# A chunked gated delta rule rewritten on 64x64 blocks, with its decay matrices prepared by GpSimd

## The chip, the cores and the metric

One NeuronCore of a Trainium2 chip runs the whole kernel in one launch. The time is the device time of that launch in microseconds (us), the median of several runs. Its engines are called here PE (TensorE), DVE (VectorE), ACT (ScalarE), POOL (GpSimd) and SP (SyncE, which issues most DMAs).

## What is computed

Two transformer layers on 512 tokens of width 1024: a layer that mixes with gated linear attention (GLA) and a gated delta rule (GDN), then one with windowed attention, each followed by a mixture of 16 experts. Only the GDN part changes. It has 4 heads of key and value width 128 and works in chunks of 64 tokens, so there are 8 chunks and 32 (chunk, head) pairs:

```python
b = jnp.cumsum(g, axis=-1)
gamma = jnp.exp(jnp.where(incl, b[..., :, None] - b[..., None, :], -jnp.inf))
k_beta = k * beta[..., None]
a_low = jnp.where(strict, jnp.einsum('bhnid,bhnjd->bhnij', k_beta, k) * gamma, 0.0)
rhs = jnp.concatenate([v * beta[..., None], k_beta * jnp.exp(b)[..., None]], axis=-1)
sol = lax.linalg.triangular_solve(eye + a_low, rhs, left_side=True, lower=True, unit_diagonal=True)
qk = jnp.einsum('bhnid,bhnjd->bhnij', q, k) * gamma
def step(state, inp):
    v_new = u_n - jnp.einsum('bhcd,bhdv->bhcv', w_n, state)
    o_n = jnp.einsum('bhcd,bhdv->bhcv', qd_n, state) + jnp.einsum('bhij,bhjv->bhiv', qk_n, v_new)
    state = d_n[..., None, None] * state + jnp.einsum('bhcd,bhcv->bhdv', ku_n, v_new)
```

q and k are normalised to length 1 per token, `incl` and `strict` are lower triangles within a chunk, and `sol` splits into u and w. The output o is RMS-normalised per head and gated.

## The kernel before

Every stage is written by hand, one instruction stream per engine, with semaphores wrapped in `Steps` objects (`S.at(t, "name")` is the value to wait for, `S.one("name")` counts it up). Nothing is scheduled by a planner: each engine does its instructions in the order in which its functions are called, and a stage ends with a drain of PE, DVE and ACT on `phase_done`.

In order: projections, GLA, GDN, output projection, experts, then layer two. The GDN stage has three parts, all in fp32.

**Preparation and inverses** (`gdn_inverses` on PE, ACT and DVE). A tile is 128 tokens, that is two chunks, and one 128x128 matrix per head holds both chunks' 64x64 triangles on its diagonal, the rest being zero. For each of four tiles DVE spreads two per-token columns into 128x512 (L2348, L2349), PE turns them into rows with two matmuls per head (L1149, L1150) and multiplies the keys with each other (L1153), DVE adds a column and a mask (L2353), ACT takes the exponential, and DVE makes the masked product (L2359) and three more passes over it (L2362, L2365, L2369). The inverse of the unit triangle is then built by five doubling levels. In a level PE multiplies a masked part by the present inverse (p, L1168), ACT copies p out of PSUM, and PE makes two products from it (y at L1173, x at L1176), which DVE subtracts from the transposed and the plain inverse (L2376, L2378) before it masks the next level (L2379). The order on PE is p of all four tiles, then y and x of each tile. Between the levels DVE does "side" units for the modulation vectors (`mix_sides`, L2090, 128x1024 each): seven here, nine before in the GLA stage. Their weights come by DMAs of SP, which keeps three in flight.

**Scan** (`gdn(t)`, four tiles). For each chunk c PE multiplies w by the state (ws, L1241), DVE subtracts (vn, L2443), PE multiplies the scaled keys by that (up, L1259), and DVE updates the state (four instructions, L2451), which the next chunk needs. Around this chain lies the next tile's preparation: decay rows (L1183, L1184), q times k (L1191), transposes of k and v (L952), the products with the inverse (L1206, L1208, `gdn_solve`), and this tile's output (L1223, L1227, `gdn_out`). ACT changes its function table between exponential and reciprocal root in each tile.

**Tail**: the last tile's norm, its transposes, and the copy of the modulation sums (`mod_sums`, L979, four 512-wide matmuls twice in the last tile and four at its end).

The code of the level on PE:

```python
for t in range(TT):
    pe.wait_ge(INV_ACT.sem, INV_ACT.at(0, f"p{l}{t}"))
    for hd in range(HEADS):
        ins = mm(bank(4 + t)[:, cols(hd)], pm[:, t, hd], xt[:, t, hd], start=True, stop=True)
```

A `mm` on fp32 gives two records of MATMUL in the profile, each with its own record of LDWEIGHTS (PEld); a transpose gives one. So "x8" is four fp32 matmuls.

Of the kernel before, what the change touches and what calls it, by code (L numbers as in the profile page):

```python
# [15 lines left out]
P = 128  # L16
# [17 lines left out]
NWORK = 18540  # L34
# [26 lines left out]
    ("tri", P), ("later", P), ("strict_bias", P), ("incl_bias", P), ("lev", 6 * P), ("in_chunk", 2 * P),  # L61
# [11 lines left out]
def constants():  # L73
    j, i = np.arange(P)[:, None], np.arange(P)[None, :]
    same = (j // CHUNK) == (i // CHUNK)
    c = {
        "ident": j == i, "tri": same & (j <= i), "later": same & (j > i),
        "strict_bias": np.where(same & (j < i), 0.0, NEG), "incl_bias": np.where(same & (j <= i), 0.0, NEG),
# [38 lines left out]
def build_block(nc, a, out):  # L117
    ctx = ExitStack()
    with ctx:
# [52 lines left out]
        def bank(b, *shape):  # L172
# [3 lines left out]
            elif len(shape) == 3:  # L176
# [84 lines left out]
        init_dve = sem("init_dve")  # L261

# [14 lines left out]
        tiles, levels = range(TT), range(1, 6)  # L277
        MAT_PE = Steps(sem("gdn_mat_pe"), [f"{n}{t}" for t in tiles for n in ("rows", "kk")] + [f"x0{t}" for t in tiles])
        MAT_ACT = Steps(sem("gdn_mat_act"), [f"{n}{t}" for n in ("exp", "x0") for t in tiles])
        MAT_DVE = Steps(sem("gdn_mat_dve"), [f"{n}{t}" for n in ("rep", "d", "at", "level0", "xt0", "level1") for t in tiles])  # L280
        INV_PE = Steps(sem("gdn_inv_pe"), [f"{n}{l}{t}" for l in levels for n in ("p", "y") for t in tiles])
        INV_ACT = Steps(sem("gdn_inv_act"), [f"p{l}{t}" for l in levels for t in tiles])
        INV_DVE = Steps(sem("gdn_inv_dve"), [f"{n}{l}{t}" for l in levels for t in tiles
                                             for n in (("xt", "x", "level") if l < 5 else ("xt", ))])

        GDP_PE = Steps(sem("gdn_prep_pe"), ["rows", "kq", "kv", "uw"])
        GDP_ACT = Steps(sem("gdn_prep_act"), ["rep", "exp", "eq", "wT", "u"])
        GDP_DVE = Steps(sem("gdn_prep_dve"), ["kb", "vb", "d", "qk", "qd", "ku"])
        GDN_DVE = Steps(sem("gdn_dve"), ["vn0", "s0", "vn1", "s1"])
        GDH_DVE = Steps(sem("gdn_norm_dve"), ["zg", "var", "n1", "n2", "n3", "rstd", "on"])  # L290
        GDN_ACT = Steps(sem("gdn_act"), ["ss", "rs"])
# [136 lines left out]
        rep = carve("work", 2, HEADS, P)  # L428
        ex = carve("work", HEADS, P)
        xt = carve("work", TT, HEADS, P)  # L430
# [4 lines left out]
        zg_b = carve("work", HEADS, P)  # L435
# [24 lines left out]
        pre = carve("work", 5, TT, HEADS)  # L460
        pexp = carve("work", 5, TT, HEADS)
# [42 lines left out]
        MOD_BANKS = [(1, 3, 6, 7), (0, 1, 2, 3)]  # L504
# [177 lines left out]
        def _(sp):  # L682
# [87 lines left out]
            sp.wait_ge(phase_done, 3)  # L770
# [70 lines left out]
        def _(pool):  # L841
# [76 lines left out]

            nc.gpsimd.dma_start(first_cols.rearrange("p n k -> p (n k)"), a["first_cols"]).then_inc(first_cols_in, 16)
# [14 lines left out]
            nc.gpsimd.memset(side_pad, 0.0).then_inc(pad_ready, 1)  # L934
            pool.wait_ge(phase_done, 3 * 2)
# [12 lines left out]
        def _(pe):  # L948
# [195 lines left out]

            def gdn_inverses():
                for t in range(TT):
                    pe.wait_ge(MAT_DVE.sem, MAT_DVE.at(0, f"rep{t}"))
                    for hd in range(HEADS):
                        mm(bank(t)[:, cols(hd)], xx[:, t, hd], cst("tri"), start=True, stop=False)  # L1149
                        ins = mm(bank(t)[:, cols(hd)], xt[:, t, hd], ident, start=False, stop=True)  # L1150
                    ins.then_inc(MAT_PE.sem, MAT_PE.one(f"rows{t}"))
                    for hd in range(HEADS):
                        ins = mm(bank(4 + t)[:, cols(hd)], qkvT[:, 4 + hd, tok(t)], qkvT[:, 4 + hd, tok(t)], start=True, stop=True)  # L1153
                    ins.then_inc(MAT_PE.sem, MAT_PE.one(f"kk{t}"))
                for t in range(TT):
                    pe.wait_ge(MAT_DVE.sem, MAT_DVE.at(0, f"xt0{t}"))
                    for hd in range(HEADS):
                        ins = turn(bank(t)[:, cols(hd)], xt[:, t, hd])
                    ins.then_inc(MAT_PE.sem, MAT_PE.one(f"x0{t}"))
                for l in range(1, 6):  # L1160
                    for t in range(TT):
                        if l == 1:
                            pe.wait_ge(MAT_ACT.sem, MAT_ACT.at(0, f"x0{t}"))
                            pe.wait_ge(MAT_DVE.sem, MAT_DVE.at(0, f"level1{t}"))
                        else:
                            pe.wait_ge(INV_DVE.sem, INV_DVE.at(0, f"level{l - 1}{t}"))
                        for hd in range(HEADS):
                            ins = mm(bank(t)[:, cols(hd)], lev_at[:, t, hd], xx[:, t, hd], start=True, stop=True)  # L1168
                        ins.then_inc(INV_PE.sem, INV_PE.one(f"p{l}{t}"))
                    for t in range(TT):  # L1170
                        pe.wait_ge(INV_ACT.sem, INV_ACT.at(0, f"p{l}{t}"))
                        for hd in range(HEADS):
                            ins = mm(bank(4 + t)[:, cols(hd)], pm[:, t, hd], xt[:, t, hd], start=True, stop=True)  # L1173
                        if l < 5:
                            for hd in range(HEADS):
                                ins = mm(bank(t)[:, cols(hd)], xt[:, t, hd], pm[:, t, hd], start=True, stop=True)  # L1176
                        ins.then_inc(INV_PE.sem, INV_PE.one(f"y{l}{t}"))
                pe.wait_ge(INV_DVE.sem, INV_DVE.at(0, f"xt5{TT - 1}"))

            def gdn_rows(t):  # L1180
                pe.wait_ge(GDP_ACT.sem, GDP_ACT.at(t, "rep"))
                for hd in range(HEADS):
                    mm(bank(1)[:, cols(hd)], rep[:, 0, hd], cst("tri"), start=True, stop=False)  # L1183
                    ins = mm(bank(1)[:, cols(hd)], rep[:, 1, hd], ident, start=False, stop=True)  # L1184
                ins.then_inc(GDP_PE.sem, GDP_PE.one("rows"))

            def gdn_kq(t):
                if t:
                    pe.wait_ge(GDP_DVE.sem, GDP_DVE.at(t - 1, "qk"))
                for hd in range(HEADS):  # L1190
                    ins = mm(bank(3)[:, cols(hd)], qkvT[:, 4 + hd, tok(t)], qkvT[:, hd, tok(t)], start=True, stop=True)  # L1191
# [1763 lines left out]
```

## Time and profile before

| | |
|---|---|
| three runs | 1446.71, 1446.88, 1451.91 us (median 1446.88) |
| profiled execution, first to last instruction (span) | 1453.9 us |
| its core time as listed | 1453.9 us, mean granted PE clock 0.920 |
| busy in the span: PE, PE weight loads | 1265.1 us (87%), 972.5 us (67%) |
| busy: DVE, ACT, POOL | 1101.2 us (76%), 708.2 us (49%), 295.1 us (20%) |
| DMA | 337.65 MB |
| GDN stage | 295.5 to 434.9 us of the span |

Busy times are sums over the whole span and hide that stages differ. For the GDN stage the timeline of one engine at a time is the view to read: it merges equal instructions in a row, gives their start and how long the group took, and in square brackets how long the engine had been idle and which instruction of which engine released it.

### The profile page before, as it was taken

The numbers are of one execution on the slowest core, as the hardware profiler recorded it, in microseconds if no ns is written. First come the engines' busy times: TensorE is split into PE (matmuls) and PEld (weight loads), VectorE is DVE, ScalarE is ACT, GpSimd is POOL, SyncE is SP. The second block draws the span as 40 slices with busy tenths as digits, with TensorE's granted clock in tenths as the row PEclk, the third lists the DMA queues.
The fourth block names the chain that finished last, engine by engine and source line by source line (L and its number), as shares of the span: only waits on it lengthen the run. The fifth ranks groups of instructions, "written<-read, shape, count | busy, mean of one in ns | idle before, by whom it ended". The sixth has DMA issues, their size and how long they took to land. (4 is left out here: it accounts for less than half of the span.)

```text
span 1453.9 us, 15567 instructions
## 1 busy us (share of the span) xinstructions
PE 1265.1 (87%) x6016; PEld 972.5 (67%) x6016; DVE 1101.2 (76%) x1329; ACT 708.2 (49%) x906; POOL 295.1 (20%) x126
## 2 busy tenths in 40 slices
PE   4897994779899879999999949977897799999992
PEld 4676883479874567888888744434446688888882
DVE  4577986668774648999999946868266499999994
ACT  6222433131351307777777613128412477777770
POOL 2000000000000003454555400000000046464631
PEclk8999996979999869999999968988996899999996
DMA  9788355003503448999999464553016599999945
GB/s 335 260 285 294 128 180 182 22 23 123 197 7 138 165 181 317 386 384 368 383 370 375 165 236 170 159 204 128 0 44 246 195 363 381 371 385 382 384 183 189
DMA packets 63824, 337.65 MB, mean 232 GB/s; under 512 B 11933, under 2 KB 12446, under 8 KB 49668
## 3 DMA queue, kind: packets, MB, share of 16 engines
q1 hardware_dynamic: 52212, 313.88, 58.1%
q0 software_dynamic: 11392, 22.39, 4.3%
q8 instruction: 50, 0.82, 0.2%
q10 hardware_dynamic: 144, 0.35, 0.1%
q14 instruction: 26, 0.21, 0.0%
HBM read 325.11 MB, written 28.84 MB: 243 GB/s over the span
## 5 line engine op out<-in xcount | busy, mean ns | idle before, releaser
L1434 PE MATMUL ps<-ring_r,work_r 128*128 128x512 f32 x536 | 212.1, 396 | 0.0
L2483 DVE TENSOR_TENSOR ring_r<-ring,early_mod_r 128x2048 fp32r<-128x2048 f32 x76 | 188.9, 2514 | 24.6 <-ACT early_mod_r L1588 24.1
L1432 PE MATMUL ps<-early_mod_r,work_r 128*128 128x512 f32 x468 | 187.7, 401 | 9.4 <-DVE work_r L2786 4.7
L1588 ACT ACTIVATE work<-ps 128x512 f32<-128x512 f32 (+3 forms) x121 | 80.2, 671 | 230.4 <-PE ps L1434 134.1
L1433 PE MATMUL ps<-early_mod_r,work_r 128*128 128x512 f32 x468 | 183.8, 393 | 0.0
L857 POOL TENSOR_TENSOR work<-work,early_mod 128x1024 f32<-128x1024 f32 x30 | 136.2, 4538 | 154.2 <-ACT work L1588 154.2
L1588 ACT ACTIVATE work_r<-ring 128x2048 fp32r<-128x2048 f32 (+2 forms) x83 | 129.6, 1581 | 64.4 <-PE ps L961 64.4
L952 PE MATMUL ps<-const,work 128*128 128x128 f32 x712 | 106.9, 295 | 55.5 <-ACT work L1588 24.1
L1588 ACT ACTIVATE early_mod_r<-ring 128x2048 fp32r<-128x2048 f32 x79 | 147.5, 1908 | 0.4 <-PE ps L1434 0.3
L952 PEld LDWEIGHTS ps<-const,work 128*128 128x128 f32 x712 | 91.4, 152 | 77.6 <-issue 25.4
L1432 PE MATMUL ps<-work_r 128*128 128x512 f32 x324 | 132.0, 407 | 8.0 <-DVE work_r L2786 4.7
L2483 DVE TENSOR_TENSOR ring_r<-ring,work_r 128x2048 fp32r<-128x2048 f32 x52 | 135.1, 2622 | 4.5 <-ACT work_r L1588 4.5
L1433 PE MATMUL ps<-work_r 128*128 128x512 f32 x324 | 128.3, 396 | 0.0
L1434 PEld LDWEIGHTS ps<-ring_r,work_r 128*128 128x128 f32 x536 | 102.2, 191 | 22.3
L1299 PE MATMUL ps<-ring,hT 128*128 128x512 f32 x256 | 111.1, 593 | 1.4 <-ACTq L2058 0.7
L1432 PEld LDWEIGHTS ps<-early_mod_r,work_r 128*128 128x128 f32 x468 | 88.6, 189 | 31.3 <-DVE work_r L2786 7.3
L849 POOL DMA_INDIRECT work<-h_rows,row_i x32 | 68.0, 2126 | 193.5 <-PE ps L952 145.8
L1433 PEld LDWEIGHTS ps<-early_mod_r,work_r 128*128 128x128 f32 x468 | 88.7, 190 | 17.0
L1299 PEld LDWEIGHTS ps<-ring,hT 128*128 128x128 f32 x256 | 48.2, 190 | 60.9 <-issue 58.4
L1323 PE MATMUL ps<-ring,hT 128*128 128x512 f32 x192 | 86.4, 609 | 1.9 <-ACT hT L1588 1.9
L1588 ACT ACTIVATE work_r<-ps 128x512 fp32r<-128x512 f32 (+1 forms) x66 | 53.4, 811 | 70.1 <-PE ps L952 70.1
L853 POOL DMA_INDIRECT y_rows<-work,dest_i x32 | 71.9, 2247 | 36.1 <-POOL work L857 23.2
(327 smaller groups left out, 2432.9 us busy)
## 6 DMA issues: line engine op xcount, KB each, us to landing
ring<-in_moe_w_up_dram SPq DMA_DIRECT2D x33, 2048.0 KB, 10.3
early_mod<-in_ada_w_dram SPq DMA_DIRECT2D x80, 512.0 KB, 4.5
ring<-in_moe_w_gate_dram SPq DMA_DIRECT2D x19, 2048.0 KB, 9.7
hT<-in_moe_w_down_dram SPq DMA_DIRECT2D x16, 2048.0 KB, 9.8
ring<-in_moe_w_down_dram SPq DMA_DIRECT2D x15, 2048.0 KB, 10.0
work<-in_moe_w_gate_dram SPq DMA_DIRECT2D x14, 2048.0 KB, 10.2
ring<-in_ab_w_in_dram SPq DMA_DIRECT2D x6, 2048.0 KB, 9.6
ring<-in_ada_w_dram SPq DMA_DIRECT2D x8, 1024.0 KB, 14.1
```

Source lines behind the costliest of these rows:

```text
L849: nc.gpsimd.indirect_dma_start(xg[buf], None, h_rows[l], bass.IndirectOffsetOnAxis(rows_, 0), bounds_check=SEQ - 1, oob_is_err=False).then ...
L853: nc.gpsimd.indirect_dma_start(y_rows[l], bass.IndirectOffsetOnAxis(rows_, 0), yb[buf], None, bounds_check=2 * SEQ - 1, oob_is_err=False). ...
L857: return nc.gpsimd.tensor_tensor(yb[buf], yb[buf], mod[:, 5 * D:6 * D], ALU.mult)
L952: return nc.tensor.transpose(dst, src, ident[0:k, 0:k])
L1299: ins = mm(bank((2 * t + n) % 3), oT[:, k, cols(t)], slot(c0 + n)[:, k], start=(k == 0), stop=(k == 7))
L1323: ins = mm(bank(j % 4), hT[:, k, cols(t)], slot(c)[:, k], start=(k == 0), stop=(k == 7))
L1432: mm(out, a_lo, w_hi, start=first_, stop=False)
L1433: mm(out, a_hi, w_hi, start=False, stop=False)
L1434: return mm(out, a_hi, w_lo, start=False, stop=last_)
L1588: return nc.scalar.activation(out, in_, fn, **kw)
L2483: v.tensor_tensor(half_of(l, m, half, True), half_of(l, m, half), highs[(2 * m + half) % MHIGHS].bitcast(F32), ALU.subtract).then_inc(SV.s ...
```

## The change

- **Blocks.** All 64x64 blocks are stored without the zeros: 16 (tile, head) pairs of 64 columns, chunk 0 on partitions 0 to 63 and chunk 1 on 64 to 127, in two halves u of eight pairs. `gdn_blocks` issues for each pair two matmuls of 64x64x64, one on the upper half of the rows and columns of the PE array and one on the lower, into the same PSUM bank. The levels, k times k, q times k, and the transposes of the inverse all go through it. DVE and ACT passes are 128x512 for eight pairs, two where there were four.
- **Decays.** Seven `tensor_tensor` of POOL (128x1024) prepare, during GLA, the masks and the spread columns of all tiles; PE then makes a decay matrix for eight pairs with two 512-wide matmuls (`gdn_decay_rows`), and ACT reads it from PSUM with the exponential. The preparation copies and the four masked additions per tile on DVE are gone, as are the per-tile decay rows in the scan. An eighth (128x2048) forms the output gate.
- **Scan.** q times k for all tiles is made in level one. The decay of the query is applied to the rows of q times state by ACT (`gdn_inter`), and DVE adds this to the part within the chunk (`head_sum`). The scaled keys are made by ACT (`gdn_k_rows`). The products with the inverse run over 64 rows of the array at a time. The tile's norm and transpose come later: the transpose of tile t-2 is in tile t.
- ACT loads its table twice in the stage.
- SP reloads x when the decay matrices are read (`MAT_PE` "d21") instead of on `phase_done` 3.

```diff
+            def gdn_blocks(b, u, lhsT, rhs):
+                for n in range(8 * u, 8 * u + 8):
+                    for c, r in enumerate(halves()):
+                        ins = mm(bank(b)[r, CHUNK * (n % 8):CHUNK * (n % 8) + CHUNK], lhsT(n, c, r), rhs(n, c, r), start=True, stop=True)
+                return ins
+            def gdn_decay_rows(u, b, rows_, cols_):
+                o = slice(8 * u, 8 * u + 8)
+                mm(bank(b), cst("in_chunk", CHUNK, P), rows_[:, o], start=True, stop=False)
+                return mm(bank(b), ident, cols_[:, o], start=False, stop=True)
...
+            def gdn_decays():
+                pool.wait_ge(PRE_DVE.sem, PRE_DVE.at(0, "colj"))
+                pool.wait_ge(GATE_PE.sem, GATE_PE.at(0, "cums"))
+                tt(dec_g, each("tri_c"), by_token(g_b), ALU.mult).then_inc(S.sem, S.one("g"))
+                tt(rows1, each("ident_c"), by_token(lbk), ALU.mult).then_inc(S.sem, S.one("k"))
+                pool.wait_ge(S.sem, S.at(0, "k"))
+                tt(rows1, rows1, dec_g, ALU.add).then_inc(S.sem, S.one("w1"))
+                tt(cols1, each("strict_c"), by_token(colj), ALU.add).then_inc(S.sem, S.one("c1"))
...
+                tt(cols2, each("incl_c"), by_token(colj), ALU.add).then_inc(S.sem, S.one("c2"))
+                tt(z_, z_, gdn_gain.unsqueeze(1).to_broadcast([P, NB, P]), ALU.mult).then_inc(gate_pool, 1)
...
             def gdn_inverses():
+                pe.wait_ge(DEC_POOL.sem, DEC_POOL.at(0, "c1"))
+                for u in range(2):
+                    gdn_decay_rows(u, u, rows1, cols1).then_inc(MAT_PE.sem, MAT_PE.one(f"d1{u}"))
...
+                    for name, b in ((("x", 5), ("y", 4)) if l < 5 else (("y", 4), )):
+                        for u in range(2):
+                            pe.wait_ge(INV_ACT.sem, INV_ACT.at(0, f"p{l}{u}"))
...
             def gdn_solve(t):
                 pe.wait_ge(GDP_DVE.sem, GDP_DVE.at(t, "vb"))
                 for hd in range(HEADS):
-                    mm(bank(2)[:, cols(hd)], kb_b[:, hd], xt[:, t, hd], start=True, stop=True)
+                    for c, r in enumerate(halves()):
+                        mm(bank(2 + c)[:, CHUNK * hd:CHUNK * hd + CHUNK], kb_b[r, hd], xt[r, HEADS * t + hd], start=True, stop=True)
...
             def gdn(t):
-                    if c == 0 and ahead:
-                        gdn_rows(t + 1)
-                    if c == 1 and ahead:
+                    if c == 0 and ahead:
                         gdn_kv(t + 1)
+                    if c == 0 and t >= 2:
+                        turn_output_b(t - 2)
-                    if c == 1 and t:
-                        turn_output_b(t - 1)
...
-                    if c == 0 and ahead:
-                        gdn_kq(t + 1)
```

On PE, the end of the p products of a level and the first products made from them. Before:

```order
L1168 MATMUL ps<-ring 128x128 [waits gdn_inv_dve]
L1168 MATMUL ps<-ring 128x128 x3
L1173 MATMUL ps<-work,ring 128x128 [waits gdn_inv_act]
L1173 MATMUL ps<-work,ring 128x128 x3
L1176 MATMUL ps<-ring,work 128x128 x4
```

Now (`ring` and `work` hold the inverse, its masked part and p, as before):

```order
L1181 MATMUL ps<-ring 64x64 [waits gdn_inv_dve]
L1181 MATMUL ps<-ring 64x64 x15
L1181 MATMUL ps<-ring,work 64x64 [waits gdn_inv_dve,gdn_inv_act]
L1181 MATMUL ps<-ring,work 64x64 x15
L1181 MATMUL ps<-ring,work 64x64 [waits gdn_inv_dve,gdn_inv_act]
L1181 MATMUL ps<-ring,work 64x64 x15
L1181 MATMUL ps<-work,ring 64x64 [waits gdn_inv_dve,gdn_inv_act]
L1181 MATMUL ps<-work,ring 64x64 x15
```

The four-head groups of 128 columns are groups of 16 matmuls of 64x64, p waits for one subtraction, and x of both halves stands ahead of y of both.

On PE, tile 1 of the scan, the work between the chunks. Before, from its first up to its second (L1259 is up, L1191 the next tile's q times k, L1241 ws, L952 the next tile's transposes of k and v, then this norm's):

```order
L1259 MATMUL ps<-work,ring 128x128 [waits gdn_prep_dve,gdn_dve]
L1259 MATMUL ps<-work,ring 128x128 x3
L1191 MATMUL ps<-work 128x128 [waits gdn_prep_dve]
L1191 MATMUL ps<-work 128x128 x3
L1241 MATMUL ps<-work,ring 64x128 [waits gdn_dve]
L1241 MATMUL ps<-work,ring 64x128 x3
L952 MATMUL ps<-const,work 128x128 [waits gdn_prep_act,gdn_prep_dve]
L952 MATMUL ps<-const,work 128x128 x7
L952 MATMUL ps<-const,work 128x128 [waits gdn_norm_dve]
L952 MATMUL ps<-const,work 128x128 x3
L1259 MATMUL ps<-work,ring 128x128 [waits gdn_dve]
L1259 MATMUL ps<-work,ring 128x128 x3
```

Now, from its first ws to its second up (L1285 is ws, L981 the next tile's transposes, L1300 up):

```order
L1285 MATMUL ps<-work,ring 64x128 [waits gdn_dve,gdn_prep_act]
L1285 MATMUL ps<-work,ring 64x128 x3
L981 MATMUL ps<-const,work 128x128 [waits gdn_prep_act]
L981 MATMUL ps<-const,work 128x128 x7
L1300 MATMUL ps<-work,ring 128x128 [waits gdn_prep_act,gdn_dve]
L1300 MATMUL ps<-work,ring 128x128 x3
L1285 MATMUL ps<-work,ring 64x128 [waits gdn_dve]
L1285 MATMUL ps<-work,ring 64x128 x3
L1300 MATMUL ps<-work,ring 128x128 [waits gdn_dve]
L1300 MATMUL ps<-work,ring 128x128 x3
```

Nothing stands any more between up and the next ws, nor between the second ws and the second up; the transposes have moved ahead of the first up.

On POOL, what stands between its last parameter load and the gathers of the experts. Before:

```order
L843 DMA par<-in_gain_cols_dram 128x8
L934 MEMSET early_mod 128x1024
L936 DMA early_mod<-in_norm_ffn_dram 128x1024 [waits phase_done]
L862 DMA h_rows<-work 128x1024 [waits tile_norm_dve] x4
L849 DMA work<-h_rows,row_i 128x1024 [waits router_dve,h_out]
L849 DMA work<-h_rows,row_i 128x1024
```

Now:

```order
L962 MEMSET early_mod 128x1024
L935 ISA
L935 TENSOR_TENSOR ring<-early_mod,work 128x1024 [waits gla_gate_pe,gdn_pre_dve,early_in]
L936 TENSOR_TENSOR hT<-early_mod,work 128x1024
L938 TENSOR_TENSOR hT<-hT,ring 128x1024 [waits gdn_decay_pool]
L939 TENSOR_TENSOR x<-early_mod,work 128x1024
L940 TENSOR_TENSOR hT<-early_mod,work 128x1024
L942 TENSOR_TENSOR hT<-hT,ring 128x1024 [waits gdn_decay_pool]
L943 TENSOR_TENSOR x<-early_mod,work 128x1024
L945 TENSOR_TENSOR work<-work,par 128x2048
L965 DMA early_mod<-in_norm_ffn_dram 128x1024 [waits phase_done]
```

Eight `tensor_tensor` stand ahead of a load that waits for the end of the GLA stage, and the instruction that loads POOL's own code (ISA) moves ahead with them.

## Rows read from the trace of the kernel before

**Rows 1.** Stretches: busy us, instructions by engine, PE clock, DMA share.

```profile
248.20:295.50 47.30, 32.18 (x160) 22.91 (x160) 30.73 (x80) 10.27 (x42) 0.00 (x0) 0.86 0.11 34
...
295.50:316.80 21.30, 13.56 (x96) 13.40 (x96) 13.68 (x36) 5.15 (x8) 0.53 (x1) 0.74 0.09 26
...
316.80:371.10 54.30, 53.55 (x464) 53.37 (x464) 44.64 (x66) 14.33 (x24) 0.00 (x0) 0.97 0.39 136
...
371.10:434.90 63.80, 57.56 (x449) 48.69 (x449) 45.90 (x122) 30.70 (x82) 0.00 (x0) 1.00 0.17 67
```

**Rows 2.** Timeline of DVE and PE, preparation: start, duration, engine, line, instruction, count, idle.

```profile
320.18 3.74 PE L1168 MATMUL ps<-ring 128*128 128x128 f32 x32
...
311.28 2.47 DVE L2359 TENSOR_TENSOR ring<-ps,ring 128x512 f32<-128x512 f32 x4
...
318.49 2.49 DVE L2369 TENSOR_TENSOR ring<-ring,early_mod 128x512 f32<-128x512 f32 x4
```

**Rows 3.** Timeline of PE, last tile and tail.

```profile
427.23 1.06 PE L1223 MATMUL ps<-work,ring 128*128 128x128 f32 x8
...
429.72 3.70 PE L979 MATMUL ps<-early_mod,const 128*128 128x512 f32 x8
```

**Rows 4.** A stretch with the lower PE clock; columns as in rows 1.

```profile
285.90:303.00 17.10, 9.68 (x41) 8.37 (x42) 12.11 (x37) 5.75 (x10) 0.53 (x1) 0.50 0.29 93
```

**Rows 5.** Timeline of DVE, second level of the inverses.

```profile
331.21 0.68 DVE L2376 TENSOR_TENSOR work<-work,ps 128x512 f32<-128x512 f32 x1
...
333.01 1.27 DVE L2090 SCALAR_TENSOR_TENSOR x<-early_mod,par,x 128x1024 f32<-128x1024 f32 x1
```

**Rows 6.** Timeline of PE, from full-width to 64-column weights in the scan.

```profile
390.15 1.06 PE L1223 MATMUL ps<-work,ring 128*128 128x128 f32 x8
...
391.13 1.25 PE L1227 MATMUL ps<-work,ring 128*64 128x128 f32 x13
```

**Rows 7.** Timeline of PE and its weight loads, narrow and wide.

```profile
1015.12 0.14 PEld L1385 LDWEIGHTS ps<-work 128*64 128x64 f32 x2 [0.17 <-issue]
...
1015.12 0.66 PE L1385 MATMUL ps<-work 128*64 128x128 f32 x8
...
188.37 0.95 PE L1016 MATMUL ps<-const,early_mod 128*128 128x1 f32 x8
```

**Rows 8.** Timeline of PE and DVE, scan of the tiles.

```profile
371.15 0.49 PE L1183 MATMUL ps<-early_mod,work 128*128 128x128 f32 x2 [0.78 <-DVE work L2376]
...
379.09 1.09 PE L1241 MATMUL ps<-work,ring 128*64 128x128 f32 x8 [0.69 <-ACT ring L1588]
...
393.14 0.49 PE L1183 MATMUL ps<-early_mod,work 128*128 128x128 f32 x2
...
397.30 1.09 PE L1241 MATMUL ps<-work,ring 128*64 128x128 f32 x8 [0.32 <-DVE work L2451]
...
406.05 0.49 PE L1183 MATMUL ps<-early_mod,work 128*128 128x128 f32 x2
...
396.12 1.12 DVE L2451 SCALAR_TENSOR_TENSOR work<-work,ps 128x128 f32<-128x128 f32 x4 [0.94 <-PE ps L1259]
```

**Rows 9.** Timeline of SP, load of the modulation sums.

```profile
372.77 0.34 SPq L769 DMA_DIRECT2D early_mod<-sum_rows  x1
```

**Rows 10.** Timeline of DVE in the GLA stage.

```profile
247.99 0.15 DVE L2265 TENSOR_TENSOR work<-work,ps 128x16 f32<-128x16 f32 x1
...
260.44 0.85 DVE L2304 TENSOR_TENSOR work<-work,ring 64x256 f32<-64x256 f32 x2
...
261.65 1.43 DVE L2322 SCALAR_TENSOR_TENSOR work<-work,ring,ps 64x128 f32<-64x128 f32 x4 [0.36 <-PE ps L1131]
```

**Rows 11.** Timeline of POOL and DVE in the experts.

```profile
602.80 2.28 DVE L2483 TENSOR_TENSOR work_r<-work,early_mod_r 128x2048 fp32r<-128x2048 f32 x1
...
604.95 2.38 POOL L857 TENSOR_TENSOR work<-work,early_mod 128x1024 f32<-128x1024 f32 x1 [5.53 <-ACT work L1588]
...
604.99 4.49 DVE L2483 TENSOR_TENSOR ring_r<-ring,early_mod_r 128x2048 fp32r<-128x2048 f32 x1
```

More of the change, by code:

```diff
@@ L275, in build_block @@
         PRE_PE = Steps(sem("gdn_pre_pe"), ["cum"])
[L277 to L288, printed above, removed]
+        levels = range(1, 6)
@@ L1143, in tok, with halves @@
                 return slice(3 + P * t, 3 + P * t + P)
-            def gdn_inverses():
[L1146 to L1161, printed above, removed]
+            def halves():
+                return [slice(CHUNK * c, CHUNK * c + CHUNK) for c in range(2)]
@@ L1170, in gdn_inverses @@
[L1170 to L1191, printed above, removed]
-                ins.then_inc(GDP_PE.sem, GDP_PE.one("kq"))
+                            pe.wait_ge(MAT_ACT.sem, MAT_ACT.at(0, f"x0{u}"))
@@ L1233, in gdn @@
                 pe.wait_ge(GDP_ACT.sem, GDP_ACT.at(t, "wT"))
-                for c in range(2):
-                    r = slice(CHUNK * c, CHUNK * c + CHUNK)
+                for c, r in enumerate(halves()):
                     if c:
@@ L1805, in gdn_prep @@
-            def gdn_prep(t):
-                b = t % 2
-                act.wait_ge(GDP_DVE.sem, GDP_DVE.at(t, "d"))
-                f(ex, ex, ACT.Exp).then_inc(GDP_ACT.sem, GDP_ACT.one("exp"))
+                for k, dst, b in (("1", pm, 0), ("2", qkt, 2)):
+                    for u in range(2):
+                        act.wait_ge(MAT_PE.sem, MAT_PE.at(0, f"d{k}{u}"))
+                        f(by_eights(dst, u), bank(b + u, 8, CHUNK), ACT.Exp).then_inc(MAT_ACT.sem, MAT_ACT.one(f"e{k}{u}"))
@@ new lines, in gdn_inverses @@
+                table(ACT.Abs_reciprocal_sqrt)
+                for u in range(2):
+                    act.wait_ge(MAT_PE.sem, MAT_PE.at(0, f"x0{u}"))
+                    f(by_eights(xx, u), bank(u, 8, CHUNK)).then_inc(MAT_ACT.sem, MAT_ACT.one(f"x0{u}"))
+                for l in levels:
+                    for u in range(2):
+                        act.wait_ge(INV_PE.sem, INV_PE.at(0, f"p{l}{u}"))
+                        if l > 1:
+                            act.wait_ge(INV_PE.sem, INV_PE.at(0, f"y{l - 1}{u}"))
+                        f(by_eights(pm, u), bank(u, 8, CHUNK)).then_inc(INV_ACT.sem, INV_ACT.one(f"p{l}{u}"))
@@ L2367, in gdn_inverses @@
[L2367 to L2379 removed]
+                M, V = MAT_DVE, INV_DVE
@@ new lines, in eight @@
+                def eight(w, u):
+                    return w[:, 8 * u:8 * u + 8]
+                for u in range(2):
+                    dve.wait_ge(MAT_PE.sem, MAT_PE.at(0, f"kk{u}"))
+                    dve.wait_ge(MAT_ACT.sem, MAT_ACT.at(0, f"e1{u}"))
+                    v.tensor_tensor(eight(at, u), bank(4 + u, 8, CHUNK), eight(pm, u), ALU.mult).then_inc(M.sem, M.one(f"at{u}"))
+                for u in range(2):
+                    dve.wait_ge(M.sem, M.at(0, f"at{u}"))
+                    v.tensor_tensor(eight(lev_at, u), eight(at, u), level(0), ALU.mult).then_inc(M.sem, M.one(f"level0{u}"))
@@ new lines, in gdn_inverses @@
+                for u in range(2):
+                    dve.wait_ge(M.sem, M.at(0, f"level0{u}"))
+                    v.tensor_tensor(eight(xt, u), cst("ident_c").unsqueeze(1).to_broadcast([P, 8, CHUNK]), eight(lev_at, u), ALU.subtract
+                                    ).then_inc(M.sem, M.one(f"xt0{u}"))
+                for u in range(2):
+                    dve.wait_ge(M.sem, M.at(0, f"xt0{u}"))
+                    v.tensor_tensor(eight(lev_at, u), eight(at, u), level(1), ALU.mult).then_inc(M.sem, M.one(f"level1{u}"))
```

345 lines of the change are left out of this document (184 added, 161 removed).

## The prediction, made before the changed kernel ran

> **What bounds the kernel now.** I read the busy shares first, then busy time by stretch, then the timelines of PE, DVE, ACT and POOL in the stage that changes. That stage is 139.4 us (295.5 to 434.9). In its inverses PE is busy 53.6 of 54.3 us, DVE 44.6, in the scan 57.6 of 63.8 against 45.9, and POOL does nothing in either or in the GLA stage [rows 1]. So PE's list is the bound, except in the preparation (PE busy 13.6 of its first 21.3 us, and at the end groups of four DVE passes of 2.5 us one behind the other, until the first level starts at 320.2 [rows 2]). The rest of the program is left alone, and shifts.
>
> **Preparation.** Before: 24.7 us. Now PE begins with two decay groups, each two 512-wide matmuls. Eight records of that width take 3.70 us at the full clock [rows 3], so 0.46 each; these eight run at the lower clock, which the same place had until 303.0 [rows 4], at twice that: 7.4 us, to 303. Two groups of k times k (0.9 each, below) end at 304.8, beside the exponentials. DVE then has eight passes, 0.60 us each start to start [rows 5]: 4.8, to 310.0. The second decay groups (3.7) and the turned inverse (1.8) fit beside these; ACT's copy takes another 0.7. First level at 311, **-9**.
>
> **One group of 16 small matmuls** decides the size. A 128-wide record costs PE 0.112 us: 32 take 3.74 [rows 2] and eight 1.06 [rows 6], so a row of n records is n starts plus some 0.17 for the end of the last. Nothing in the trace has 64 rows of weights on either half, or 64 columns of data with 64 of weights. Nearest from above: 64-column weights, 128 columns of data, two column halves by turns. Two weight loads start within 0.01 us of each other, and eight records take 0.66 us, 0.06 each, where one half alone needs 0.11 [rows 7]. So halves load and multiply side by side. Is the weight load then the floor? With one column of data, eight full-width loads still take 0.95 us, 0.10 to 0.11 each [rows 7], so a load costs its own columns' time; 64 columns should cost 0.057 in a half, as does the data. With two halves: 16 x 0.057 = **0.91 us** a group, from below. If the halves took turns it is 1.82. I take 0.91, as the two halves do run together in the row nearest to it.
>
> **Levels.** Before 50.9 us (320.2 to 371.1), 10.7 a level. Now PE has six groups, 5.5 us, and DVE becomes the bound: six passes of 0.60 and two side units of 1.25 [rows 5], 6.1 us. Level one has one side unit but two passes for q times k: 6.1 as well. Four levels 24.4, the start 1.1 until DVE's first pass, level five (no side units) 5: 30.5 us, to 341.5. **-20**. ACT's copies (0.6) hide under PE's other half.
>
> **Scan.** From the last subtraction to the first ws: 8.0 us before (371.15 to 379.09) [rows 8]. Now transposes 0.9, two DVE passes 1.5, solve 1.8, copy 0.7, with handovers 5.5: **-2.5**. A tile is 12.9 us before (393.14 to 406.05) [rows 8]. Now PE's records: ws, transposes, up, ws, up, 0.89 each, output transposes 0.45, the two products of solve 0.9 each, the two of the output 0.9 each, 8.5 us. To that come two waits that had cover. Between up and the next ws stood 0.9 us of q times k, and 0.32 was left [rows 8]; the state update of 1.12 with two handovers now shows 1.4. Between ws and up stood transposes; vn (0.68 as a 512-wide pass [rows 5], and handovers) shows 1.0. A change from full-width to 64-column weights costs more: the eight starts of L1223 are 0.11 apart, the next record follows the last by 0.20 [rows 6]. I count eight such changes a tile, three more than before, as 0.1 each, since their other cost is in the waits. 8.5 + 2.4 + 0.8 is 11.7 with the last of them partly covered: 11.3. Three tiles: **-5**. DVE has 7.5 us a tile (five 512-wide passes 3.2, two updates 2.2, the norm 1.1, small ones 1.0), ACT less than its 7.7 of before (a quarter of 30.7 [rows 1]). The norm's Newton steps stand ahead of the state update on DVE, and make the update end 2 us later, which solve and output (3.6) cover; without that cover it would cost 2 a tile.
>
> **Last tile and tail.** The modulation matmuls do not change. Behind the output (1.8 now, 2.5 before, 427.2 to 429.7 [rows 3]) the chain is longer: four scaled copies on ACT (0.9), the sum on DVE (0.7), squares, root, Newton, norm, turn, copy, against squares onward before; and the two waits of the scan show here too. **+2.5**. The sums that the last tile needs were issued by SP at 372.8 [rows 9], some 46 us ahead of their reader; now last side unit (338) to reader (381) is 43. No wait. SP's reload of x is behind that load in both, so its earlier semaphore changes nothing.
>
> **POOL and GLA.** POOL starts when the `colj` chain of DVE ends (248.1) [rows 10]. Alone a pass takes 2.38 us [rows 11], so seven take 17 and the gate 4.8: the first mask at 258, the second at 265, all by 270 alone, by 285 if each is doubled. PE asks for them at 296. The cost is elsewhere: a DVE pass with both inputs in SBUF that met a POOL pass took 4.49 where its like alone took 2.28 [rows 11], while passes that read PSUM kept their time. GLA has such passes once a tile (L2304, twice 0.42), and only 0.36 us of slack behind them [rows 10]. Bounds: 0, if they miss each other, and 8 x 2.2 = 17, if each POOL pass holds up one. About four of them meet with half a pass or more left: **+4**. POOL's later load of the norm gains comes where it did.
>
> **Edits that cost nothing.** Four table loads less on ACT (idle 33 us of the scan [rows 1]); the smaller constants; the SP semaphore.
>
> **Sum.** -9 -20 -2.5 -5 +2.5 +4 = -30. The profiled execution spans 1453.9 us, 7.0 above the median of the runs (1446.9), so it gives about 1424 for such an execution and **1417 us** for the median. About 0.5% (7 us) is what a measurement of this kernel can tell from no change.
>
> **Rivals.**
>
> *The halves take turns.* In every place where the trace has halves together they share all 128 rows. A group is then 1.82 us: six are 10.9 a level against 10.7, the inverses gain nothing. Preparation still saves 6 and the scan's start and tiles 5, less 2.5 for the tail and 4 for POOL, less 2 for groups in the scan: -2.5 in the stage, near **1447**. Against it: the load rows. The Trainium skill, "TensorEngine Tiling (Array Packing)", section on PSUM pressure, says that different row tiles cannot access the same PSUM bank at the same time; here the two halves of a group write one bank, on different partitions. By that rule the time is this rival's. No row here shows two row halves, so it stays open. Chance 0.13.
>
> *PE's clock falls.* The scan was granted 1.00 and the inverses 0.97; GLA, with its waits, 0.86 [rows 1]. The new scan waits 2.4 of 11.3 us. At the lower clock a tile's 8.5 us of records double: +34 over four tiles, near **1450**. If half the tiles: 1434. For: idle PE stretches were followed by it [rows 4]. Against: GLA's own tiles had waits of a like share. Chance 0.07.
>
> *Slower: each step from one row half to the other drains the array*, as from full-width to narrow weights [rows 6]. A pair of records then takes 0.26 us, a group 4.2, a level 25 against 10.7. It decides from 0.11 us of extra time a step on: that makes a group 1.8, where the gain is gone. At the full price +70 in the inverses and +20 in the scan, less the 12 saved elsewhere: near **1525**. Against: column halves change without it [rows 7]. The Trainium skill, same page, key properties, says that changing the tiling mode drains, not changing the tile. Chance 0.04.
>
> *Slower: POOL's passes with a repeated element are slow.* The trace has only plain ones. The second mask needs seven passes by 306; above 8.3 us a pass PE waits, above 13 the gain is gone; at 17 it is +30: **1477**. Chance 0.03.
>
> *The halves overlap in part, or POOL holds GLA up at its upper bound*: gain 8 to 20, 1427 to 1439. Chance 0.10.
>
> **The numbers.** Forecast 0.63, 1417, its own range 1405 (no contention, a shorter tail, level groups that let DVE's passes run closer) to 1430 (POOL at its upper bound). The range 1404 to 1448 takes in the partial cases, the clock's half case and the halves that take turns. Faster: 0.63 + 0.10 + half of the clock case 0.03, and 0.02 of the first rival: 0.78. Same: 0.11 + 0.04 = 0.15. Slower: 0.07.
>
> **What would show it.** Right: first level at 309 to 316 (plus GLA's delay), a group of 32 records in 0.9 to 1.2 us, levels of 6.1 with DVE without gaps, tiles of 11.3 with waits of 1.4 and 1.0, POOL done before 290, L2304's successor longer than 0.42 in some tiles. Wrong: groups of 1.8 or more; a granted clock under 1.00 in the scan; POOL's fourth or seventh pass releasing PE; a GLA stage longer by over 10 us.

## The result and the profile after

| | before | changed kernel |
|---|---|---|
| median of 20 runs | 1449.8 us | 1439.3 us (1428.2 to 1449.4) |
| ratio, 95% interval | | 0.992 (0.990 to 0.995) |
| profiled execution: span, mean granted PE clock | 1453.9 us, 0.920 | 1445.5 us, 0.909 |
| 128x16 group of PE in GLA (246.6, now 247.9) to the end of the GLA stage | 49.0 us | 57.1 us |
| preparation | 24.7 us | 11.9 us |
| five levels | 50.9 us | 35.5 us |
| last subtraction to first ws | 8.0 us | 7.9 us |
| tiles 0, 1, 2 (ws to ws) | 13.0, 12.9, 12.9 us | 18.9, 14.4, 14.5 us |
| tile 3 and tail | 16.9 us | 19.0 us |

The kernel is faster, by 10 us (0.8%) where 30 were forecast; the value lies inside the range given, but the gain is a third of the forecast one. The stages show why one number is not enough: preparation and levels gave 28 us, and GLA and the tiles took 17 back. The runs of the changed kernel spread over 21 us with their mean granted PE clock, from 0.919 in the shortest (1428.2) to 0.901 and 0.906 in the two longest, and the profiled one (1447.5) is near the long end, so its trace shows more of what the clock costs than a median run has.

Stretches of the changed kernel: length, busy time of PE, weight loads, DVE, ACT and POOL, granted clock, DMA share, GB/s.

```profile
249.50:305.00 55.50, 34.98 (x161) 24.70 (x161) 38.12 (x80) 10.38 (x43) 19.89 (x8) 0.82 0.09 29
305.00:316.90 11.90, 11.25 (x144) 6.66 (x144) 5.47 (x9) 5.77 (x10) 0.59 (x1) 1.00 0.12 46
316.90:352.40 35.50, 29.94 (x960) 28.90 (x960) 26.31 (x35) 6.41 (x11) 0.00 (x0) 1.00 0.54 178
352.40:427.10 74.70, 62.76 (x448) 51.72 (x448) 29.81 (x89) 25.57 (x88) 0.00 (x0) 0.73 0.19 73
```

Against [rows 1], the scan's clock stands out: 0.73 for 1.00, a mean over stretches at its two levels, 1.00 (2.4 GHz) and 0.50 (1.2 GHz). And the levels have 5.6 us in which PE is idle; the timeline of PE in the levels says where:

```profile
304.89 1.13 PE L1186 MATMUL ps<-hT,early_mod 128*128 128x512 f32 x2 [0.72 <-ACTq L2069]
...
316.92 2.08 PE L1181 MATMUL ps<-ring 64*64 64x64 f32 x64 [0.67 <-ACT ring L1626]
...
324.68 2.08 PE L1181 MATMUL ps<-ring 64*64 64x64 f32 x64
326.59 2.03 PE L1181 MATMUL ps<-ring,work 64*64 64x64 f32 x64
...
336.86 0.69 PE L1181 MATMUL ps<-ring 64*64 64x64 f32 x18
339.70 1.50 PE L1181 MATMUL ps<-ring 64*64 64x64 f32 x45 [2.15 <-issue]
...
350.02 1.61 PE L1181 MATMUL ps<-work,ring 64*64 64x64 f32 x47 [1.98 <-issue]
```

"x64" is two groups of 32 records, and from 324.68 to 326.59 they take 1.91 us: **0.95 a group**, where 0.91 was forecast for halves side by side and 1.82 for halves by turns. So that rival falls, and with it the drain at each step, in spite of one PSUM bank for both. But at 336.86 PE stops after 18 records of a group. Nothing in the program stands there to wait for, and the releaser is "issue".

In the scan, PE's timeline has the two waits that were forecast (1.4 and 1.0 us), measured as 1.22 and 0.85, and eight ws records in 1.97 us, which took 1.09 before [rows 8]:

```profile
360.33 1.97 PE L1285 MATMUL ps<-work,ring 128*64 128x128 f32 x8 [0.70 <-ACT ring L1626]
...
367.41 1.97 PE L1285 MATMUL ps<-work,ring 128*64 128x128 f32 x8 [1.22 <-DVE work L2493]
370.23 1.43 PE L1300 MATMUL ps<-work,ring 64*128 64x128 f32 x5 [0.85 <-DVE work L2482]
```

Windows cut where the granted clock steps (same columns as above) show three stretches at the lower level, called falls of the clock below. The first follows a gap of 1.98 us in the last level and a wait of 0.78; the other two begin beside the waits of 1.22 and 0.85 in tiles 1 and 2, and go on while PE is busy almost without a gap (6.80 of 6.80 us, 6.46 of 6.80):

```profile
352.20:379.50 27.30, 22.94 (x146) 20.23 (x147) 6.36 (x15) 4.49 (x13) 0.00 (x0) 0.50 0.52 200
379.50:386.30 6.80, 4.74 (x37) 3.96 (x36) 4.37 (x10) 3.52 (x16) 0.00 (x0) 1.00 0.00 0
386.30:393.10 6.80, 6.80 (x61) 6.35 (x61) 3.01 (x14) 1.29 (x3) 0.00 (x0) 0.50 0.01 2
393.10:400.00 6.90, 5.17 (x48) 4.40 (x44) 3.41 (x8) 3.92 (x17) 0.00 (x0) 0.99 0.00 0
400.00:406.80 6.80, 6.46 (x52) 6.34 (x54) 3.98 (x15) 1.17 (x4) 0.00 (x0) 0.50 0.01 2
```

In GLA, the timelines of POOL and DVE show two long passes, where the like of before took 0.85 for two [rows 10]:

```profile
265.00 4.68 POOL L945 TENSOR_TENSOR work<-work,par 128x2048 f32<-128x2048 f32 x1
...
253.75 3.39 DVE L2351 TENSOR_TENSOR work<-work,ring 64x256 f32<-64x256 f32 x2
...
264.41 5.56 DVE L2351 TENSOR_TENSOR work<-work,ring 64x256 f32<-64x256 f32 x2
```

The second ends at 269.97, just behind POOL's gate multiply (265.00 to 269.68).

### The profile page after: what moved, and what is told of

Same layout as the page of the kernel before. It is cut to its first block and busy times, and to the rows that moved or that the text cites. A ratio compares the mean times of both kernels' runs of the same rounds, so it can differ in the third digit from the quotient of the medians.

```text
span 1445.5 us, 16580 instructions
## 1 busy us (share of the span) xinstructions
PE 1247.7 (86%) x6560; PEld 947.2 (66%) x6560; DVE 1058.6 (73%) x1240; ACT 695.8 (48%) x901; POOL 326.0 (23%) x134
## 5 line engine op out<-in xcount | busy, mean ns | idle before, releaser
L864 POOL TENSOR_TENSOR work<-work,early_mod 128x1024 f32<-128x1024 f32 x30 | 146.1, 4871 | 152.4 <-ACT work L1626 152.4
L981 PE MATMUL ps<-const,work 128*128 128x128 f32 (+1 forms) x696 | 105.3, 295 | 52.8 <-ACT work L1626 23.9
L981 PEld LDWEIGHTS ps<-const,work 128*128 128x128 f32 (+1 forms) x696 | 89.5, 153 | 74.9 <-issue 25.9
L2524 DVE TENSOR_TENSOR ring_r<-ring,work_r 128x2048 fp32r<-128x2048 f32 x52 | 126.2, 2452 | 4.5 <-ACT work_r L1626 4.5
L1472 PEld LDWEIGHTS ps<-early_mod_r,work_r 128*128 128x128 f32 x468 | 88.3, 189 | 16.9
## 6 DMA issues: line engine op xcount, KB each, us to landing
work<-in_moe_w_gate_dram SPq DMA_DIRECT2D x14, 2048.0 KB, 10.5
```

The source lines that it names most:

```text
L864: return nc.gpsimd.tensor_tensor(yb[buf], yb[buf], mod[:, 5 * D:6 * D], ALU.mult)
L981: return nc.tensor.transpose(dst, src, ident[0:k, 0:k])
L1472: mm(out, a_hi, w_hi, start=False, stop=False)
L2524: v.tensor_tensor(half_of(l, m, half, True), half_of(l, m, half), highs[(2 * m + half) % MHIGHS].bitcast(F32), ALU.subtract).then_inc(SV.s ...
```

## The experiments

Three losses were to be explained: 8.1 us in GLA, 4.5 us of gaps in the levels, and the clock. All ratios are to the kernel before, the changed kernel's being 0.992.

**e1, the gate behind GLA.**

```diff
-                z_ = pzb.rearrange("p t (a b) -> p (t a) b", a=HEADS)
-                tt(z_, z_, gdn_gain.unsqueeze(1).to_broadcast([P, NB, P]), ALU.mult).then_inc(gate_pool, 1)
...
             gdn_decays()
             pool.wait_ge(phase_done, 3 * 2)
+            z_ = pzb.rearrange("p t (a b) -> p (t a) b", a=HEADS)
+            nc.gpsimd.tensor_tensor(z_, z_, gdn_gain.unsqueeze(1).to_broadcast([P, NB, P]), ALU.mult).then_inc(gate_pool, 1)
```

> The output gate's multiply (4.68 us on GpSimd) runs behind the end of the GLA stage instead of beside its second tile. Theory A (a DVE pass with both inputs in SBUF waits until a running GpSimd instruction has ended): L2351 of tile 1 falls from 5.56 to 0.85 us, the GLA stage from 55.7 to about 51, the ratio to the kernel before from 0.992 to about 0.989. Theory B (the GLA stage is longer for another reason, such as its PE clock, which was 0.5 in part of it): the pass gets short but the stage stays near 55.

0.9885 (0.985 to 0.992). L2351 of tile 1 is short again, and the GLA part takes 51.9 us for 57.1, so a pair of passes longer by 4.7 had cost 5.2. The gate now runs beside the preparation (300.45 to 305.00), where DVE has next to nothing to do.

```profile
265.65 0.88 DVE L2351 TENSOR_TENSOR work<-work,ring 64x256 f32<-64x256 f32 x2
```

**e2, POOL's passes in pieces.**

```diff
-                tt = nc.gpsimd.tensor_tensor
+                def tt(o, x_, y_, op):
+                    for n in range(0, NB, 4):
+                        ins = nc.gpsimd.tensor_tensor(o[:, n:n + 4], x_[:, n:n + 4], y_[:, n:n + 4], op)
+                    return ins
```

> All eight GpSimd passes in place but in pieces of four (tile, head) pairs: 128x256 (gate 128x512). Theory A (the wait lasts as long as the GpSimd instruction that is running): no DVE pass is held for more than some 1.5 us at a time, the GLA stage is 50 to 52 us, the time like e1's. Theory B (the two engines share a rate): the long L2351 stay near 3.4 and 5.6 us and the stage near 55.7.

0.986 (0.981 to 0.991), GLA part 52.6 us. Timelines of POOL and DVE (the pass is L2354 here):

```profile
265.04 5.30 POOL L933 TENSOR_TENSOR work<-work,par 128x512 f32<-128x512 f32 x4
...
258.73 1.42 DVE L2354 TENSOR_TENSOR work<-work,ring 64x256 f32<-64x256 f32 x2
...
266.63 2.58 DVE L2354 TENSOR_TENSOR work<-work,ring 64x256 f32<-64x256 f32 x2
```

The same POOL work is there, and the wait shrinks with its pieces: the pair of DVE passes takes 1.42 beside pieces of 0.6 to 0.7 us and 2.58 beside pieces of 1.3, where it took 3.39 and 5.56 beside whole ones. Two engines at half rate would make it 1.7 in every case. So a DVE pass waits for the running instruction to end. The Trainium skill, "SBUF — State Buffer", section on the two sides of SBUF, calls this an exclusive lock held for the whole instruction; these rows agree.

**e11, all of POOL's passes behind GLA** (with e3's filler): `gdn_decays()` moved behind the wait for `phase_done`.

> e3, with all eight GpSimd passes behind the end of the GLA stage. Theory A (the longer GLA stage is due to these passes alone): from the last conv-gate product (the 128x16 group) to the stage's end 49.0 us as before, against 57.1 in the changed kernel, every L2351 0.85 for two; the first decay matmul waits for POOL some 8 us and the second mask for 7 more, so the time is near e3's or up to 8 us above it. Rival: the GLA stage stays above 52 us, as it is shifted or its clock falls at another place.

0.9846 (0.982 to 0.987). All L2366 (the same pass) are short, and the GLA part takes 49.3 us, against 57.7 in e3 and 49.0 before: the longer GLA is POOL's doing, to within 0.3 us. PE then waits 8.93 and 1.47 us for the masks behind it, so the place beside GLA is the better one once the collisions are short (e8, below, has it there and gets to 0.979).

**e3, filler in PE's waits.** Before a wait of the scan PE transposes a constant into a spare piece of PSUM:

```diff
+            def fill(n, dst):
+                for _ in range(n):
+                    turn(dst, ident)
...
                     if c:
+                        if ahead:
+                            fill(9, spare)
                         pe.wait_ge(GDN_DVE.sem, GDN_DVE.at(t, "s0"))
...
+                    if c == 1 and ahead:
+                        fill(6, spare)
                     pe.wait_ge(GDN_DVE.sem, GDN_DVE.at(t, f"vn{c}"))
```

> Transposes of a constant into an unused part of a PSUM bank fill PE's waits in the scan: 6 ahead of the wait for the last subtraction, 11 and 6 in the scan's start, and in tiles 0 to 2 nine between up and the next ws, six between the second ws and its up. Theory C (the clock falls after PE's waits): the granted clock stays at 1.00 from 352 to 410, tiles take 11.5 to 12 us instead of 18.9, 14.4 and 14.5, and the time falls by 12 to 18 us, ratio 0.980 to 0.984. Theory D (the clock falls because a 64x64 product uses a quarter of the array, whatever stands between): it still falls to 0.5 for 20 us and more, and the time stays or rises by up to 5 us, as the filler then costs double.

0.983 (0.980 to 0.986). Windows of the tiles, columns as above:

```profile
361.60:372.70 11.10, 10.97 (x121) 9.58 (x120) 4.91 (x12) 2.67 (x7) 0.00 (x0) 1.00 0.84 330
372.70:383.80 11.10, 10.97 (x124) 9.63 (x121) 7.39 (x22) 4.86 (x19) 0.00 (x0) 1.00 0.13 52
383.80:395.30 11.50, 11.37 (x128) 10.02 (x125) 7.38 (x22) 5.34 (x20) 0.00 (x0) 1.00 0.01 1
```

The products of the scan are the same and the clock does not fall, so the 64-row products are not the cause of its fall; nor are the small ones of the levels, 35.5 us of them at 1.00 in the changed kernel. From the last level to the output projection: 58.8 us for 74.7. The filler does two things at once, it ends the waits and gives PE more products, and no run takes these apart.

**e6 and e7, filler at one place only**: e6 keeps the 6, 11 and 6 transposes of the scan's start, e7 the nine and six of each tile.

> Of e3's filler only the 6, 11 and 6 transposes ahead of the scan's first products; PE's waits in the tiles are back. Theory C1 (each fall of the clock follows the waits just before it): the long fall at the scan's start (352 to 379 before) is gone, the two falls of about 7 us each in tiles 1 and 2 stay and one in tile 0 may join them; the time 7 to 11 us below the changed kernel's. Theory C2 (one disturbed stretch at the start upsets the whole scan): no fall at all, and the time like e3's or better.

> Of e3's filler only the nine and six transposes a tile. Theory C1: the fall at the scan's start stays, for 15 to 27 us, and filler at the lower clock makes tile 0 up to 3 us longer; no fall in tiles 1 and 2, which take 11.1 to 11.5; the time 3 to 7 us below the changed kernel's. Theory C2: falls in tiles 1 and 2 too.

e6: 0.989 (0.987 to 0.991); e7: 0.988 (0.985 to 0.990). Windows of e6, then of e7:

```profile
359.00:366.00 7.00, 4.93 (x38) 4.16 (x39) 3.78 (x8) 1.47 (x5) 0.00 (x0) 1.00 0.91 348
366.00:373.00 7.00, 7.00 (x64) 6.55 (x65) 1.12 (x4) 1.08 (x2) 0.00 (x0) 0.51 0.62 254
373.00:379.80 6.80, 4.73 (x42) 3.96 (x39) 3.97 (x9) 3.56 (x16) 0.00 (x0) 1.00 0.00 0
379.80:386.60 6.80, 6.80 (x58) 6.35 (x57) 3.41 (x14) 1.29 (x3) 0.00 (x0) 0.50 0.01 2
386.60:418.00 31.40, 25.66 (x219) 18.61 (x217) 16.27 (x53) 16.29 (x57) 0.00 (x0) 1.00 0.00 1
```

```profile
353.40:367.00 13.60, 12.63 (x69) 10.89 (x70) 2.62 (x7) 2.98 (x10) 0.00 (x0) 0.50 0.80 310
367.00:415.00 48.00, 44.02 (x419) 34.63 (x418) 26.34 (x81) 22.47 (x80) 0.00 (x0) 1.00 0.02 8
```

Each fall lies beside waits that were left, and none where they were filled: e6 has none at the scan's start and two in tiles 0 and 1, e7 one at the start and none in the tiles. But the waits do not always bring one: tile 2 of e6, and tiles 1 and 2 of e5 (below), kept the clock with the same waits of 1.22 and 0.85. What decides stays open. In time e7 is as forecast (7 us below the changed kernel by the ratios), e6 is not (4 to 5 us, for 7 to 11). Both kernels also have a fall of 3.4 us in the levels, behind a gap for instructions.

**e4, quiet DMA.** The loads of the side units shrink to 512 bytes, and SP's 4 MB of output weights wait for the end of the inverses. The modulation vectors of layer two are then made from stale data, so the outputs are wrong, and the whole run took 1557.5 us (1.075). That tokens go to other experts is the likely reason, which no run shows; only the GDN stage is read.

```diff
+                if KD * SIDE_A + 3 <= u < KD * SIDE_B:
+                    sp.dma_start(side_stage(u)[0:16, 0:8], a["ada_w"][l].rearrange("(k p) f -> p k f", p=P)[0:16, k, 1024 * n:1024 * n + 8]).then_inc(side_in[u % 3], 16)
...
+            sp.wait_ge(INV_PE.sem, INV_PE.at(0, "y51"))
             load_columns(("abo", 0), a["ab_w_out"][0], range(0, D, 512))
```

> Between the side units' first three loads and the end of the inverses SP loads next to nothing: 13 of the 512 KB loads shrink to 512 bytes (DVE's passes stay, on stale data), and the 4 MB of output weights wait for the end of the inverses. Theory E (PE's gaps in the middle of a group, 2.15 and 1.98 us at 337.6 and 348.0, are waits for its own instructions, whose 16 KB blocks queue behind data): the gaps vanish, levels 3 to 5 take 6 us or less each, the levels 30 to 31 us for 35.5, and the scan starts at the full clock. Theory F (the gaps have another cause, such as the rate at which the blocks are asked for): they stay, in places, at 1 to 2 us.

The gaps are gone; what is left is the wait for DVE that the forecast had. Timeline of PE, then of DVE:

```profile
335.32 1.10 PE L1185 MATMUL ps<-ring 64*64 64x64 f32 x32
336.78 1.15 PE L1185 MATMUL ps<-ring 64*64 64x64 f32 x32 [0.36 <-DVE ring L2428]
```

```profile
331.06 2.67 DVE L2140 SCALAR_TENSOR_TENSOR x<-early_mod,par,x 128x1024 f32<-128x1024 f32 x2
...
337.24 2.67 DVE L2140 SCALAR_TENSOR_TENSOR x<-early_mod,par,x 128x1024 f32<-128x1024 f32 x2
...
343.42 2.67 DVE L2140 SCALAR_TENSOR_TENSOR x<-early_mod,par,x 128x1024 f32<-128x1024 f32 x2
```

A level is 6.18 us, DVE without a gap, and the levels take 31.4 us for 35.5. What the gaps wait for is read from the DMA view: DMA share in 40 equal slices and the queue of instructions, ahead of the gap at 337.5 (331 to 339) in the changed kernel,

```profile
DMA  9663100000000000966686598599689968542110
...
q8 instruction: 2, 0.03, 1.5%
```

and in e4 from 313 to 349:

```profile
DMA  0000000000000003910000000000000000000359
...
q8 instruction: 8, 0.13, 1.4%
```

The instructions come by DMA in blocks of 0.13 MB / 8 = 16 KB, one in 36/8 = 4.5 us, and where the DMA engines carry next to nothing else PE never stops. The blocks themselves show it too. In e4 they start at 329.0, 332.5 and 336.1 us, 3.5 and 3.6 apart; in the changed kernel, in the same levels, at 325.7, 331.4, 337.3, 341.3 and 347.4, up to 6.1 apart, and PE goes on 1.3 to 1.6 us after those of 331.4, 337.3 and 347.4 have ended. So they come late while data is in flight; when PE had asked for each is in no record. Part of theory E fell: the scan did not start at the full clock, since its own waits remain (0.76 from 347 to 419). The Trainium skill, "Runtime: NRT & Kernel Launch", section on instruction fetch, tells of such blocks and calls the cost of crossing one mostly hidden; here it is hidden in e4 and costs 2.15 us at one crossing of the changed kernel.

**e5, halves one after the other.**

```diff
-                for n in range(8 * u, 8 * u + 8):
-                    for c, r in enumerate(halves()):
+                for c, r in enumerate(halves()):
+                    for n in range(8 * u, 8 * u + 8):
                         ins = mm(bank(b)[r, CHUNK * (n % 8):CHUNK * (n % 8) + CHUNK], lhsT(n, c, r), rhs(n, c, r), start=True, stop=True)
```

> Every group of 16 small matmuls of gdn_blocks issues its eight of the upper half first, then its eight of the lower; the work is the same. Theory G (the two halves multiply side by side only where their matmuls alternate in PE's list): a group takes 1.8 to 1.9 us for the 0.95 of the changed kernel, six make a level of 11, the levels 56 us for 35.5, the time 22 to 26 us above the changed kernel's. Theory H (the array runs the halves side by side in either order, or the 0.95 has nothing to do with the halves): the group stays near 0.95 and the time the same.

0.997 (0.995 to 0.999). By line, 305 to 372, e5 and then the changed kernel (busy us, mean ns):

```profile
L1181 PE MATMUL ps<-ring 64*64 64x64 f32 x320 | 17.0, 221 | 0.0
```

```profile
L1181 PE MATMUL ps<-ring 64*64 64x64 f32 x320 | 11.0, 219 | 3.1 <-issue 2.1 <-ACT ring L1626 0.7
```

Two groups take 3.02 us for 1.91 (1.5 a group, not the 1.8 expected), a level 9.05 and the levels 46.6 (not 56). The order in PE's list is what makes the difference; whether 1.5 is a half alone or some overlap is left was not tried. The time rises by only 0.5%, some 6 us, and not by 22 to 26: the levels lose 11 us, but PE, now without a pause for instructions, has the clock at 0.50 for 14 us of the scan and not for 41, which gives 10.5 back in the profiled execution. Its tiles 1 and 2 have their waits and still the clock at 1.00, and take 11.1 and 11.5 us; why the clock stays up there is not shown. Windows of e5, the scan and then tiles 1 and 2:

```profile
363.00:427.20 64.20, 51.74 (x448) 41.59 (x448) 30.28 (x90) 25.60 (x88) 0.00 (x0) 0.89 0.20 79
...
385.70:396.75 11.05, 8.98 (x108) 7.97 (x105) 7.38 (x22) 4.86 (x19) 0.00 (x0) 1.00 0.01 1
396.75:408.20 11.45, 9.39 (x112) 8.38 (x109) 7.38 (x22) 5.33 (x20) 0.00 (x0) 1.00 0.01 1
```

**e8 to e10, together.** e8 is e1, e2 and e3; e9 adds e4's late output weights; e10 puts one side unit behind each half of a level:

```diff
                         v.tensor_tensor(eight(xt, u), eight(xt, u), bank(4 + 2 * u, 8, CHUNK), ALU.subtract).then_inc(V.sem, V.one(f"xt{l}{u}"))
+                        if 1 < l < 5:
+                            mix_sides(1)
```

> e1, e2 and e3 together: filler in all of PE's waits, GpSimd's seven passes in pieces of 128x256, the gate behind the GLA stage. If the two losses are independent: the GLA stage within 2 us of the 49.0 of before, tiles at 11.1 to 11.5, 6 to 8 us below e3, ratio 0.977 to 0.980. If the GLA stage's own length hangs on where its clock falls: any gain there between 0 and 8 us.

> e8, and SP's 4 MB of output weights wait for the end of the inverses. Theory E (PE's gaps inside groups of levels 3 to 5, of 0.8, 1.3 and 2.1 us in e8, are waits for its 16 KB blocks of instructions behind data): only the last gap, which lies beside that 4 MB load, goes (2 us); the first two, beside the side loads, stay. Ratio 0.976 to 0.979; if the weights then come late for the output projection, PE waits for them near 402 and the time rises instead.

> e9, and in levels 2 to 4 the two side units of DVE stand one behind each half's last subtraction and not both at the level's end, so that their 512 KB loads come one at a time. Theory E: all gaps inside groups are under 1 us; the levels take 31 to 32 us for 35.5; ratio 0.975 to 0.978. Rival: PE's next p waits for DVE instead, as the unit stands ahead of the second half's subtraction, and the levels stay at 34 us or more.

0.979 (0.977 to 0.980), 0.978 (0.975 to 0.981), 0.978 (0.976 to 0.981). e8's GLA part takes 49.6 us and its stage 106.2 (295.4 to 401.6) for 122.2: the losses are independent. In e9 the last gap is gone and two of 0.4 and 1.1 us stay, as expected. In e10 all are gone, but PE waits for DVE in their place, as the rival said (with less than its 34 us): the levels take 33.1 us against 31.0 in e9, from the first p to the end of the last product.

```profile
323.94 1.15 PE L1185 MATMUL ps<-ring 64*64 64x64 f32 x32 [1.32 <-DVE ring L2443]
```

e8 to e10 beat both kernels, e9 and e10 at 1418.2 and 1416.8 us beside 1448.8 for the kernel before. The three can't be told apart by time.

## Why the prediction was wrong

By its own steps, in us, between the two profiled executions:

| step | forecast | measured |
|---|---|---|
| preparation | -9 | -12.8 |
| levels | -20 | -15.4 |
| scan start | -2.5 | -0.1 |
| three tiles | -5 | +9.0 |
| last tile, tail | +2.5 | +2.1 |
| POOL beside GLA | +4 | +8.1 |

The rest of the 8.4 us between the spans lies outside (1.3 more ahead of GLA's last part, 0.6 less behind the stage).

**The three tiles failed**, by 14 us, and the scan's start by 2.4. The step that failed is the clock in the scan's term: 8.5 us of records a tile were priced at the full clock, and the granted clock was 0.73. The rest of the term was right: where the clock stayed at 1.00, a tile takes 11.1 and 11.5 us with its waits (e5) and 11.1, 11.1 and 11.5 with filler in them (e3), 11.3 forecast, and the two waits are where they were put. The case stood among the rivals with a chance of 0.07, on the argument that GLA's tiles have waits of a like share; but GLA's granted clock was 0.86 [rows 1], which spoke for the fall and not against it. The clock was at 0.50 for 41 of the scan's 74.7 us, and filler took 15.9 us out of it. The rival's price for half the tiles, from 1417 to 1434, was a fair one, and its chance far too low. Why PE's waits brought a fall here and not in every tile is open.

**Levels**: the mechanism held (halves side by side at 0.95, then DVE as the bound at 6.1, measured 6.18 in e4). Missing was a term for PE's own instructions: 0.33, 2.15 and 1.98 us. Blocks of instructions start less than 4 us apart in the first levels (318.5, 322.2 and 325.7), where 14.5 us lay between them before (324.8, 339.3 and 353.8), and no term looked at that.

**POOL beside GLA**: right mechanism, size off by two. "About four of them meet" was a guess over passes of equal length. Two pairs of DVE passes met POOL and lost 2.5 and 4.7 us; the second waited for the gate, twice as long as the rest. A wait of this kind costs what is left of the instruction that is running.

**Preparation**: the eight decay records ran at the full clock (3.6 us from 304.89 to 308.52) and not in the forecast 7.4 at the lower one, which is the whole difference. That was luck: the low stretch ended at 304.4, just ahead of them. In e3, with a GLA as long and the stage from 308.0, it ended at 311.2, and the preparation took 13.6. **Scan start**: most of the gain is there in e3 (6.2 us from the inverses' end at 355.4 to ws at 361.6) and was lost to the clock. The tail came as forecast.

The rival of the halves that take turns was summed wrongly: 2.5 us less than 1446.9 is 1444, not 1447. No chance turns on it.

## What to carry to other kernels

Count the waits of PE that lose their cover, and where the granted clock of a like place is below 1.00, price the records behind them at the lower clock too, with a chance to match. When instructions become small, ask how fast their code must arrive and what else the DMA engines carry then. Work given to POOL beside DVE passes with two SBUF inputs should be cut into short pieces, or put where DVE rests.

## What was not expected of the hardware

- Alternating 64x64 products on the two row halves take 0.030 us a record (64 in 1.91), with both writing one PSUM bank; half after half they take 0.047 (64 in 3.02). By the rule of the Trainium skill that the prediction weighed ("TensorEngine Tiling (Array Packing)", PSUM pressure), they should not have run together; e5 and the changed kernel show that they do, on different partitions of that bank. Whether 0.030 is the rate of the array or of issue was not tried.
- The clock stays at 0.50 for 6.8 us although PE is busy all through it (6.80 of 6.80 us from 386.3), and for 27.3 at the scan's start (22.9 of 27.3 busy).
- Waits of 1.22 and 0.85 us, with 1.1 us of products between them, went with a fall in two tiles of the changed kernel, and did not in tile 2 of e6 and tiles 1 and 2 of e5; in tile 3, where modulation products fill the second wait, the clock stayed at 1.00.
